# Attention orders planned by due time, and the gated unit's operand read in memory order

### What does this kernel compute?

```python
def block(qblk):                       # attend(): one block of queries
    s = jnp.einsum('bqhgd,bkhd->bhgqk', qblk, kf)
    p = jax.nn.softmax(s, axis=-1)
    return jnp.einsum('bhgqk,bkhd->bqhgd', p, vf)
...
# diff_attention()
o = rmsnorm(o1 - lam * o2, p['diff_subln_g']) * (1.0 - lam_init)
...
# ssm_mixer(), after the scans in both directions
y = ys[0] + ys[1] + uf * p['ssm_d'].astype(F32).reshape(SSM_GROUPS, SSM_GROUP)
g = jax.nn.gelu(y.reshape(b, t, SSM_WIDTH))
z = g @ p['ssm_w_glu'].astype(F32)
out = z[..., :SSM_WIDTH] * jax.nn.sigmoid(z[..., SSM_WIDTH:])
...
mixed = jnp.concatenate([o_diff, o_gqa, o_ssm, o_mla], axis=-1).astype(h.dtype)
return mixed @ p['w_out'], own + (hT_re, hT_im)
```

### What does the change do?

The planner gives every operation two times, one until its result can be used and one for which it occupies its engine, orders the side work by the latest start that still meets its due time (unit work is put 40 us ahead), leaves VectorE free ahead of a unit's end, and balances ScalarE between exps and side work. A step's PV work is planned as two halves, `pve` and `pvo`, issued even first, and `ce` waits for the even half alone. The gated unit's matmuls read `ygT` in memory order; the bank then holds the columns in another order, and VectorE's two operations (`z2c`, `zout`) step through it. Of the tables and `attention_work`, whose list of dependencies stays almost the same, only the head is shown.

```diff
+KIND = dict(
+    score=("pe", 0.59, 0.435), pve=("pe", 0.37, 0.218), pvo=("pe", 0.37, 0.218), S=("pe", 0.49, 0.33), y=("pe", 0.58, 0.41),
...
+    exp=("act", 1.02, 0.93), ral=("act", 0.63, 0.53), rae=("act", 0.63, 0.53), drl=("act", 0.7, 0.6), dre=("act", 0.64, 0.54),
...
+    ce=("dve", 1.4, 1.33), co=("dve", 1.4, 1.33), rr=("dve", 0.53, 0.46), rt=("dve", 0.7, 0.63), dif=("dve", 0.79, 0.72),
...
+SIGNAL, TILE_LANDS, PARAMS_LAND, YG_LANDS = 0.15, 4.6, 8.0, 20.0
...
-        put(("ce", u), "dve", 1.4, pre, 0)
-        put(("co", u), "dve", 1.4, [("ce", u)], 0)
+        put(("ce", u), ("pve", LAST[u]), *old)
+        put(("co", u), ("ce", u), ("pvo", LAST[u]))
...
+def attention_orders(ada, stage=225.0, step=1.05, first=40.0, urgent=0.0):
...
+            by = stage
+            if y[0] in ("ce", "co"):
+                by = begins.get(y[1] + (1 if y[0] == "ce" else 2), stage)
+            latest[y] = min([by] + [latest[z] - lag for z, lag in feeds[y]]) - KIND[y[0]][1]
+        return latest[x]
+
+    rank = {x: start_by(x) - (first if x[0] in ("ce", "co", "rr", "rt", "un", "dif", "dsq", "dsum", "drl", "dre", "dout") else 0.0)
+            for x in work}
+    left = {e: sorted((x for x in work if engine[x] == e), key=lambda x: rank[x]) for e in ("pe", "act", "dve", "pool")}
...
-            can = [x for x in left[e] if start_of(x) <= now and (e != "pe" or bank_free(x, now))]
-            pick = min(can, key=lambda x: (work[x][3], x[1], x)) if can else None
+            can = [x for x in left[e] if start_of(x) <= now + 1e-9 and (e != "pe" or bank_free(x) <= now + 1e-9)]
+            pick = can[0] if can else None
+            if e == "dve" and pick and pick[0] not in ("ce", "co") and exps:
+
+                i = next((i for i in sorted(LAST.values()) if ("pve", i) not in landed), None)
+                if i is not None:
+                    due = landed[("exp", i)] + 0.6 if ("exp", i) in landed else now + (i - begun + 1.0) * step
+                    if due > now - 0.3 and now + KIND[pick[0]][2] > due + 0.5:
+                        can = [x for x in can if now + KIND[x[0]][2] <= due + 0.5]
+                        pick = can[0] if can else None
             stream = main if e == "pe" else exps if e == "act" else []
             if stream:
-                ok = start_of(stream[0]) <= now
-                turn = stream[0][0] != "pv" and not aside[e]
-                if ok and not (pick and turn):
...
+                t = start_of(stream[0])
+                slack = rank[pick] + behind - now if pick else 0.0
+                if t <= now + 1e-9:
+                    if not pick or (e == "act" and owed > 0.0 and slack > urgent):
+                        pick = stream[0]
+                elif pick and e == "act" and t < never and t - now < KIND[pick[0]][2] - 0.1 and owed > 0.9 and slack > urgent:
                     pick = None
...
-    def pe_pv(l, i):
+    def pe_pv(l, i, e):
...
             n = qc.stop - qc.start
-            for e in range(2):
-                if k == 0 and j == 0:
-                    for w in sPE.new(*hold[obank(u, e)]):
-                        pe.wait_ge(*w)
...
+            at = (2 * j + e) * n
+            if k == 0 and j == 0:
+                for w in sPE.new(*hold[obank(u, e)]):
+                    pe.wait_ge(*w)
...
-        ins.then_inc(*pe_pv_c.mark((l, i)))
+        if e:
+            ins.then_inc(*pe_pv_c.mark((l, i)))
         if k == nk - 1:
-            for e in range(2):
-                hold[obank(u, e)] = [(v_un, (l, u, e))]
+            if e == 0:
+                ins.then_inc(*pe_even.mark((l, i)))
+            hold[obank(u, e)] = [(v_un, (l, u, e))]
...
-                                rhs=ygT[:, kc, :, 64 * g:64 * g + 64].rearrange("p s k -> p k s"), start=(kc == 0), stop=(kc == 1))
+                                rhs=ygT[:, kc, :, 64 * g:64 * g + 64], start=(kc == 0), stop=(kc == 1))
...
-            for w in sDVE.new((pe_pv_c, (l, LAST[u])), *([(g_un, (l, u - 2))] if u >= 2 else []),
+            for w in sDVE.new((pe_even if i == 0 else pe_pv_c, (l, LAST[u])), *([(g_un, (l, u - 2))] if u >= 2 else []),
...
-            dve.tensor_scalar(glu_t[f], bank(7), -42.0, None, op0=MAX).then_inc(*v_ax.mark((l, "z2c", f, g)))
+            dve.tensor_scalar(glu_t[f].rearrange("p (k s) -> p k s", s=8), bank(7).rearrange("p (s k) -> p k s", s=8), -42.0, None, op0=MAX).then_inc(*v_ax.mark((l, "z2c", f, g)))
...
-            tt(Ht[:, 4 + f, g * 512:(g + 1) * 512], bank(7), glu_t[f], MUL).then_inc(*v_ax.mark((l, "zout", f, g)))
+            by_token = lambda t: t.rearrange("p (k s) -> p k s", s=8)
+            tt(by_token(Ht[:, 4 + f, g * 512:(g + 1) * 512]), bank(7).rearrange("p (s k) -> p k s", s=8), by_token(glu_t[f]), MUL).then_inc(
+                *v_ax.mark((l, "zout", f, g)))
```

More of the change, by code:

```diff
@@ L204 @@
 ON_ACT = (len(UNITS) - 2, len(UNITS) - 1)
+KIND = dict(
+    score=("pe", 0.59, 0.435), pve=("pe", 0.37, 0.218), pvo=("pe", 0.37, 0.218), S=("pe", 0.49, 0.33), y=("pe", 0.58, 0.41),
+    dsum=("pe", 0.38, 0.22), z2=("pe", 0.59, 0.44), z1=("pe", 0.59, 0.44), ada=("pe", 0.34, 0.2),
+    exp=("act", 1.02, 0.93), ral=("act", 0.63, 0.53), rae=("act", 0.63, 0.53), drl=("act", 0.7, 0.6), dre=("act", 0.64, 0.54),
+    ye=("act", 0.52, 0.42), yl=("act", 0.61, 0.51), yx=("act", 0.52, 0.42), ze=("act", 0.63, 0.53), zl=("act", 0.72, 0.62),
+    zx=("act", 0.63, 0.53),
+    ce=("dve", 1.4, 1.33), co=("dve", 1.4, 1.33), rr=("dve", 0.53, 0.46), rt=("dve", 0.7, 0.63), dif=("dve", 0.79, 0.72),
+    dsq=("dve", 0.8, 0.73), dout=("dve", 0.8, 0.73), dec=("dve", 0.9, 0.83), T=("dve", 1.08, 1.01), scan=("dve", 1.65, 1.58),
+    HT=("dve", 1.6, 1.53), ys=("dve", 0.54, 0.47), z2c=("dve", 0.69, 0.62), zout=("dve", 0.69, 0.62), adac=("dve", 0.21, 0.14),
+    un=("pool", 1.29, 1.29), W=("pool", 1.04, 1.04), HP=("pool", 2.0, 2.0), ysq=("pool", 0.95, 0.95), yw=("pool", 0.58, 0.58),
+    yz=("pool", 0.99, 0.99), yk=("pool", 1.17, 1.17), yg=("pool", 1.1, 1.1), adai=("pool", 0.57, 0.57), wo=("pool", 0.56, 0.56))
@@ L207, in attention_work, with put @@
+SIGNAL, TILE_LANDS, PARAMS_LAND, YG_LANDS = 0.15, 4.6, 8.0, 20.0
+FREES = dict(S="T", y="ys", dsum="drl", z2="z2c", z1="zout", ada="adac")
+ODD_LATER = False
 def attention_work(ada):
     work = {}
-    def put(name, engine, length, after, rank):
-        work[name] = (engine, length, after, rank)
+    def put(name, *after):
+        work[name] = list(after)
     for u, (g, _, dst) in enumerate(UNITS):
-        pre = [("pv", LAST[u])]
-        if u >= 2:
-            pre += [("un", u - 2)] + ([("dif", u - 2)] if UNITS[u - 2][2][0] == "d" and UNITS[u - 2][2][2] == 1 else [])
-        put(("ce", u), "dve", 1.4, pre, 0)
-        put(("co", u), "dve", 1.4, [("ce", u)], 0)
[L220 to L223, removed]
-        else:
[L225 to L241, removed]
@@ L242, in attention_work @@
-    for gp in range(8):
-        old = [("HP", gp - 1, 0), ("HP", gp - 1, 1), ("yg", gp - 1), ("scan", gp - 1, 1), ("y", gp - 1, 1)] if gp else []
-        put(("dec", gp), "dve", 0.65, old[3:4], 2)
-        for d in range(2):
[L246 to L291, removed]
+        old = [("un", u - 2)] if u >= 2 else []
@@ new lines, in attention_work @@
+        if u >= 2 and UNITS[u - 2][2][0] == "d" and UNITS[u - 2][2][2] == 1:
+            old += [("dif", u - 2)]
+        put(("ce", u), ("pve", LAST[u]), *old)
+        put(("co", u), ("ce", u), ("pvo", LAST[u]))
+        end = "rae" if u in ON_ACT else "rt"
+        put(("ral" if u in ON_ACT else "rr", u), ("co", u))
+        put((end, u), ("ral" if u in ON_ACT else "rr", u))
+        first, same, before = pair_of(u) if dst[0] == "d" else (None, None, None)
+        if dst[0] == "m" or dst[2] == 0:
+            put(("un", u), (end, u), *([("dout", same)] if same is not None else []))
+            continue
@@ new lines, in attention_work @@
+        put(("un", u), (end, u), ("un", first))
+        put(("dif", u), ("un", u))
+        put(("dsq", u), ("dif", u), *([("dsum", before)] if before is not None else []))
+        put(("dsum", u), ("dsq", u), *([("dout", before)] if before is not None else []))
+        put(("drl", u), ("dsum", u))
+        put(("dre", u), ("drl", u))
+        put(("dout", u), ("dre", u))
+    for gp in range(8):
+        put(("dec", gp), *([("scan", gp - 1, 1)] if gp else []))
+        for d in range(2):
+            put(("S", gp, d), ("prm", gp), *([("HP", gp - 1, d)] if gp else []))
+            put(("T", gp, d), ("S", gp, d))
+            put(("W", gp, d), ("T", gp, d))
+            put(("scan", gp, d), ("W", gp, d), ("dec", gp))
+            put(("HT", gp, d), ("scan", gp, d))
+            put(("HP", gp, d), ("HT", gp, d), *([("y", gp - 1, 1)] if gp else []))
+        put(("y", gp, 0), ("HP", gp, 0), ("HP", gp, 1), *([("yg", gp - 1)] if gp else []))
+        put(("y", gp, 1), ("y", gp, 0))
+        for name, after in (("ys", ("y", gp, 1)), ("ysq", ("ys", gp)), ("yw", ("ysq", gp)), ("yz", ("yw", gp)), ("yk", ("yz", gp)),
```

(163 more changed lines are left out.)

### What does the profiler show before the change?

How to read it: one execution, slowest core, us unless ns; L and a number is a source line. 1 busy time by engine, 2 the same in 40 slices (tenths; PEclk the granted TensorE clock), 3 DMA queues, 4 the chain that set the end, 5 groups by cost and what they waited for, 6 DMA issues and landing times.

```text
span 1893.6 us, 25568 instructions; the slowest of 8 cores (1871.5 to 1893.6 us)
## 1 busy us (share of the span) xinstructions
PE 1581.4 (84%) x7766; PEld 709.8 (37%) x7766; DVE 1072.0 (57%) x1965; ACT 880.9 (47%) x1263; POOL 510.4 (27%) x658
## 2 busy tenths in 40 slices
PE   1657668777897999998998777787798999999995
PEld 0333224343333344444443323343332444444442
DVE  6663576987443666565335256698745473242334
ACT  3634558877782432111124366687788340302123
POOL 4244604766221002222310320277621000000000
PEclk9888789999998999999999888899999999999997
DMA  9753705443549052323332840434332702323203
GB/s 181 220 145 103 95 7 109 89 95 57 105 92 185 19 112 45 67 62 73 69 87 106 181 87 5 110 82 89 64 74 67 160 3 45 67 38 74 45 1 134
DMA packets 95140, 163.14 MB, mean 86 GB/s; under 512 B 36784, under 2 KB 55856, under 8 KB 89248
## 3 DMA queue, kind: packets, MB, share of 16 engines
q0 software_dynamic: 37616, 76.11, 25.6%
q1 hardware_dynamic: 57392, 85.40, 14.2%
HBM read 195.55 MB, written 42.01 MB: 125 GB/s over the span
## 4 chain that ended last, share of the span: by engine, by line
PE 56%; DVE 18%; issue 9%; POOL 6%; DMA 5%; ACT 5%; SPq 0%; DVEq 0%; ACTq 0%; POOLq 0%
PE pp L1954 17%; PE pp L1930 16%; PE pp L1498 5%; PE pp L1519 5%; PE pp L1908 3%; DVE Qr L827 2%; PE pp L1245 2%; PE pp L1607 2%; DVE Xr L1708 2%; DVE Xr L1645 2%; PE pp L643 1%; DMA Ur<-wada 1%; DVE Xr L1629 1%; ACT Nr L637 1%; DMA ndk<-Xr 1%
## 5 line engine op out<-in xcount | busy, mean ns | idle before, releaser
L1532 ACT ACTIVATE Xr<-pp 128x1024 bf16<-128x1024 f32 x416 | 411.2, 1024 | 121.3 <-PE pp L1498 116.3
L1930 PE MATMUL pp<-Hr,Vr 128*128 128x512 bf16 x1536 | 341.0, 382 | 0.0
L1954 PE MATMUL pp<-Kr,Vr 128*128 128x512 bf16 x1536 | 338.0, 382 | 0.0
L1940 ACT ACTIVATE Vr<-pp 128x512 bf16<-128x512 f32 x192 | 114.5, 598 | 441.9 <-PE pp L1930 429.4
L1519 PE MATMUL pp<-Xr,Vr 128*128 128x512 bf16 (+1 forms) x896 | 258.8, 370 | 46.3 <-DVE Xr L1645 46.3
L1498 PE MATMUL pp<-Qr,Kr 128*128 128x512 bf16 (+1 forms) x896 | 254.5, 372 | 31.1 <-DVE Qr L1411 15.8
L1963 DVE SCALAR_TENSOR_TENSOR Xr<-pp,mod_sb,Xr 128x512 f32<-128x512 f32 x192 | 143.2, 750 | 160.6 <-PE pp L1954 159.4
L1930 PEld LDWEIGHTS pp<-Hr,Vr 128*128 128x128 bf16 x1536 | 150.9, 99 | 182.6 <-issue 5.9
L1954 PEld LDWEIGHTS pp<-Kr,Vr 128*128 128x128 bf16 x1536 | 150.9, 98 | 182.3 <-issue 4.6
L1946 DVE TENSOR_TENSOR Kr<-Vr 128x512 bf16<-128x512 bf16 x192 | 90.1, 477 | 192.7 <-ACT Vr L1940 192.6
L1245 PE MATMUL pp<-Hr,Xr 128*128 128x512 bf16 x480 | 135.0, 435 | 23.2 <-DVE Xr L1371 10.8
(11 more groups left out here) (215 smaller groups left out, 2018.7 us busy)
## 6 DMA issues: line engine op xcount, KB each, us to landing
Vr<-w POOLq DMA_DIRECT2D x32, 1024.0 KB, 10.7
Ur<-wada POOLq DMA_DIRECT2D x80, 256.0 KB, 4.3
Xr<-xT SPq DMA_DIRECT2D x4, 2048.0 KB, 15.2
Xr<-prm_dr SPq DMA_DIRECT2D x16, 512.0 KB, 3.9
Xr<-tab_dr SPq DMA_DIRECT2D x16, 384.0 KB, 4.5
xpark<-Xr SPq DMA_DIRECT2D x3, 2048.0 KB, 6.5
yT<-Xr SPq DMA_DIRECT2D x3, 2048.0 KB, 6.3
Xr<-win POOLq DMA_DIRECT2D x20, 256.0 KB, 6.7
```

Of the source, the lines that this page charges most:

```text
L1532: act.activation(out=pT[i % 3], in_=PP[i % 2][:, :], func=AF.Exp, scale=UNITS[u][1]["sc"]).then_inc(*a_ex.mark((l, i)))
L1930: ins = pe.matmul(bank(b), lhsT=W1V[n % 4][:, c, m0:m0 + 128], rhs=Ht[:, c, g * 512:(g + 1) * 512], start=(c == 0), stop=(c == 7))
L1940: act.activation(out=rl[n % 4], in_=bank(PBANK["w1", l, q, g, j]), func=AF.Relu).then_inc(*a_rl.mark((l, q, g, j)))
L1954: ins = pe.matmul(bank(b), lhsT=W2V[2 + j // 4][:, j % 4, f * 128:(f + 1) * 128], rhs=aT[:, j, g * 512:(g + 1) * 512], start=(j == 0), sto ...
```

### How fast was the old version?

| | before |
|---|---|
| time, median of 3 runs | 1894.13 us |
| profiled execution: its time / span of the slowest core | 1894.65 us / 1893.6 us |
| PE busy | 1581.4 us, 84% |
| DVE busy | 1072.0 us, 57% |
| ACT busy | 880.9 us, 47% |
| POOL busy | 510.4 us, 27% |
| exps (L1532), 416 of them | 411.2 us busy, 121.3 us idle before them |
| chain that ended last | PE 56%, DVE 18%, issue 9%, POOL 6%, DMA 5%, ACT 5% |

### What was predicted before the run?

The attention stage, 30% of the span, was taken as bound by waits in fixed orders, no engine filling it. Matmul saving and new plan summed to 2 x (11 + 11) = 44 us, predicting 1850 us, range 1818 to 1886.

### Faster or slower?

Run time went down by 0.57%.

The changed kernel took 1888.21 us (median of 9 runs) against 1896.62 us for the kernel before in the same rounds; over the undisturbed runs the ratio is 0.9943, 95% interval 0.9924 to 0.9962. That is 0.6% faster, some 11 us, where 44 us were forecast. (Three of the nine runs were disturbed, with one die at a lower clock; medians are over all runs, and every ratio here leaves disturbed runs out.)

What follows compares the result with a forecast made beforehand.

Steps and rivals of the forecast that it cites:

- The gated unit's operand: Attention stage: 24 matmuls a layer at 1030 ns fall towards 380, freeing 15.6 us of PE, 11 us of it on the path.
- VectorE's stepped reads of the bank: Gated unit in the attention stage: VectorE stepping through the bank was taken as free.
- The new plan and the split PV work: Attention stage: PV waits for bank copies (21.5 us a layer) and exp waits for scores (58.5) shrink, 11 us a layer together.
- that what the stage saves, the kernel saves: Whole kernel: the attention stage's savings, 2 x (11 + 11) = 44 us, were counted in full, giving 1850 us.
- The strongest way to the other side: Attention stage: later scan and gated unit grow it some 25 us a layer beyond matmul saving, about 1935 us; slower by over 2%: 0.07.

### Why was the prediction wrong?

The main cause of the small gain: the attention stage did become 34.6 us shorter over the two layers, but the new orders let the gated unit end it, 6 to 8 us after the last exp. The second token group's residual (the layer's input, to which the output projection's result is added) is reloaded into memory that the gated unit reads until its end; the output projection now waits for this reload and became 24.3 us longer over the two layers. With the reload of the second and third group left out, the changed kernel took 1859.5 us, ratio 0.9826 to the kernel before, where the whole change has 0.9943; the same left out of the kernel before gained nothing (ratio 1.0036).

**The gated unit's operand (forecast 11 us a layer): right.** Its 24 matmuls a layer fell from 1030 to about 379 ns. Put alone into the old kernel, this shortened the stage by 12.2 and 10.6 us, and the kernel took 1875.13 us, ratio 0.9893. The matmuls gave back some 15 us of TensorE a layer; that ScalarE keeps the rest of it off the path, as forecast, was not tested. The Trainium skill, "SBUF — State Buffer", section "Door 1: The DMA port swizzle", says that SBUF is read in lines of 16 bytes and that each access to a new line pays, so that 8 bf16 elements are the free stride; the old operand stepped 192 elements, and by that rule the trace agrees, 1030 against 379 ns.

**VectorE's stepped reads of the bank (forecast: free): right.** They took 688 and 692 ns, against 692 ns for both before. The Trainium skill, "VectorE: DVE Perf Modes", section "Mode 1× (REGULAR) — the baseline", says that this mode takes any stride and PSUM operands, one result a cycle; the unchanged durations agree.

**The new plan and the split PV work (forecast 11 us a layer): mis-sized by half, and not by the path named.** Alone they shortened the stage by 9.1 and 2.4 us, on top of the operand by 8.1 and 3.7. The PV matmuls' wait for the bank copies, which the split and the free VectorE were to cut, hardly moved: 46.3 us over both layers before, 41.0 after, 39.9 with plan and split alone. Which part of the plan made the 11.8 us was not taken apart.

**The step that failed: that what the stage saves, the kernel saves.** The forecast took 22 us a layer out of the stage, 44 in all, and ended there. The stage itself gave 34.6, 9.4 less; the other 24.3 us were lost behind it, since the sum did not ask what the next stage waits for. Before, the gated unit ended 25 us ahead of the last exp, and the second group's reload went out with the last steps: on core 1 it started 26 us ahead of the projection and had landed before it began. The projection had no wait for it, and so no row of the waits showed it. In the changed kernel the reload starts 1 us behind the projection's first matmul there, and VectorE waits 23.2 us for its last part. The new orders finish the scan later (219.4 instead of 186.3 us after the first exp in the first layer, 195.6 instead of 185.5 in the second) and the steps sooner, and in the second layer they also spread the gated unit: it takes 52 us from its first matmul to its last, where the faster operand alone made it 40. All three eat the head start, and the projection went from 52.9 and 50.9 to 65.2 and 62.9 us. It takes no late scan to lose this: with only the reload held back until the units were done, the old kernel took 1916.91 us, ratio 1.0138. And with nothing but the due time of the second layer's side work moved from 225 to 200, its gated unit ended 20 us earlier, that layer's projection was back at 50.9 us and the kernel at 1872.94.

**The strongest way to the other side: half seen.** It said that the scan would be put later and the gated unit with it, and priced that as a longer stage, 1935 us. The scan was put later, but the stage did not grow; the price came after the stage, through a transfer that the prediction had not looked at. The plan alone did end slower than the kernel before, at 1909.3 us.

Which of the planner's rules puts the first layer's scan 33 us later (the 40 us of preference for unit work, VectorE kept free, or the due times) was not taken apart; that the plan does it and not the operand is shown, as the scan ends at 219.3 us with the plan alone and at 186.4 with the operand alone.

### What carries over to other kernels?

Before counting what a shorter stage saves, list what the next stage needs and what releases each of it; a transfer that waits for nothing today is only as good as its head start, and a planner that knows only the end of its own stage can spend exactly that. Work whose end frees memory for a reload should be due by the reload's length ahead of the stage's end: moving one due time from 225 to 200 brought one layer's projection here from 62.9 back to 50.9 us. And where a change joins two ideas, time each alone: here one was worth 19 us and the other cost 15.

### What did the hardware show that was not expected?

The third group's 2 MB transfer landed 14.4 us after its issue in the kernel before and 38.6 us in the changed one on the same core. In both it goes out within 6 us of four 1 MB loads of MLP weights; in the changed one the second group's 2 MB go out with them as well. The second group's eight transfers of 256 KB took 3.4 to 5.5 us to land when they went out ahead of the weights, and 4.9 to 34.5 us among them. So the late reload is delayed twice here: it starts later, and it meets more traffic.

While TensorE stood waiting in the projection its granted clock fell. Over the first layer's projection on core 1 it is 0.84 after and 0.95 before, over the second's 0.90 and 0.99. These are means of a stretch: most of it ran at the upper level, 2.4 GHz, and more of it than before at the lower one, 1.2 GHz. From 592.4 to 606.0 us the granted clock is 0.50, the lower level; TensorE's matmuls had stopped at 588.6 us and went on at 601.5. The clock makes the smaller part of the lengthening: on core 1 the two projections grew by 16.0 and 11.5 us, of which TensorE stood idle behind VectorE's waiting line for 12.9 and 8.1 us. The rest goes with the matmuls at the lower level (up to 634 ns against 379), 27 and 15 of 192 after against 11 and 0 before.

Leaving 8 MB of transfers out of the kernel before made it no faster, rather 0.36% slower (interval 0.14 to 0.58%), with the stage and the projection as they were. Why was not looked into.
